# One decoder step on eight cores: queries' parts folded in one quad, rope products of two groups together, first rows by two k, final norm's rows fetched earlier, three stores

## Chip, cores and metric

The kernel runs on the 8 cores of one Trainium2 chip. Its time is the device time of the slowest core, in microseconds.

## The reference

One decoder layer with a final norm is computed in fp32, for 512 prompt rows and 8 samples of 4 rows each. Cut to what matters here:

```
h = RMSNorm(x);  z = h @ w_in          # q 512 | kv 256 | rope 64 | u 1024 | v 1024
q = RMSNorm(z_q) @ w_q_up              # 8 heads, 128 + 64 (rope)
q_abs = q_nope @ w_uk;  kv_c = RMSNorm(z_kv);  k_pe = rope(z_rope)
s = q_abs . kv_c + rope(q_pe) . k_pe   # causal softmax over latent rows, o = p @ kv_c
cm = gelu(u) * (tril(W_s) RMSNorm(gelu(v)) + b)
x += [RMSNorm(o @ w_uv) | RMSNorm(cm)] @ w_out
x += memory attention (4 heads, 256 memory rows):  RMSNorm(x) @ w_mem_q, @ w_mem_o
x += relu(RMSNorm(x) @ w_up)^2 @ w_down;  y = RMSNorm(x)
```

The outputs are y, the latent and rope rows, the memory keys and values, and the samples' v rows.

## The kernel before

Each core owns 64 prompt rows and one sample, and computes the latent keys of all 512 prompt rows for itself. Its activations stand as 3 groups of 32 rows (GR = 3, the third is the sample's 4 rows repeated). Weights come as a stream of 188 loads of 1 MB each (some smaller) in the order of `STREAM`, each into a slot of on-chip memory. SP issues all of them, in order (`load_weights`, issue at L402), and waits before each until the load that had the slot is used (semaphore `used`, counted by TensorE) or until the region is free. There are 9 slots at first; others open as regions of the mixer are no longer needed (`OPENS`).

TensorE's order is written out by hand, and so are those of the other engines, with waits on semaphores. An fp32 product of 128 rows by 512 columns shows as two records, each with a weight load. Where only 32 rows of output are wanted, four products go to the four column groups of the array, each with its own columns of weights (a quad, L1014, L1071): their four partial sums then stand in the four quarters of the partitions and are added later, or each quarter is another part of the columns.

The stages in order, with the lines that the change and the prediction touch:

- Latent keys: `kv_block` (L1001, L1005) multiplies four sets of rows, `x_blocks`, with the first weights. VectorE scales the rows first (`scale_chunk`, L726, `scale_sets`, L730). SP fetches the rows and the weights of block 0 at L404 to L408.
- Queries, low rank: `k_parts` (L1014) leaves four partial sums per group in quarters. VectorE takes them out (`q_low_parts`, L770), and `turn_parts` (L1022) adds the quarters and transposes at once: 12 products with the parts as weights and a folding matrix of 32 columns as moving operand. VectorE scales the outcome in three pieces (L773), ScalarE squares it (L535), VectorE sums (L776); L1117 gives the statistics.
- Values: `v_load` (L1034, L1038), eight calls, stand between the steps of the queries and keys as cover for the other engines.
- Queries up (L1126), transposes of keys (L1138, L1141) and queries (L1151, L1154), absorbed queries (L1163).
- Scores: `prompt_scores(g)` makes four groups, each two products over the latent (L1175) and one over the 64 rope rows (L1176) into one bank. VectorE adds the causal mask, takes the maximum and makes the bias (L817 to L819), ScalarE the exponential (L564).
- Past rows are transposed (L1197); then `u_load` (L1049), which waits for the Gelus of the values (`v_gelu`, L569).
- Mixer output (L1071), memory keys, queries and values (L1061, L1014); the memory queries go through `turn_parts` a second time (L1022 at 255 us), with `QMT` copied by ScalarE at L641.
- Feed-forward part: 64 loads up and 64 down (`whole`, L1071), three quads for each; rows are turned by four transposes (`turn_packed`, L1080).
- End: residual (L926), the final gain (`FG`, POOL L486 and VectorE L974), root (L500), scaling (ScalarE L698, VectorE L978), two stores by SP (L416, L418).

POOL fetches what is not in the stream, in its own order: constants, past rows, caches, and the final gain after the memory stage (L482, behind `used` of "mo"). The causal mask is a part of the constants `C`; it is last read at L817.

The order around the scores, before:

```
prompt_scores(0); prompt_scores(1); v_load(6)
prompt_scores(2); prompt_scores(3); v_load(7)
pe.wait_ge(ld_past, 16); pe.wait_ge(s_bias, 4); past_turn(0)
pe.wait_ge(v_gelu, 2);   u_load(0)
```

Of the kernel before, what the change touches and what calls it, by code (L numbers as in the profile page):

```python
# [14 lines left out]
P = 128  # L15
# [33 lines left out]
GR = 3  # L49
# [4 lines left out]
STREAM = (("kv", 4), ("q", 4), ("v", 2), ("qup", 4), ("v", 6), ("u", 8), ("out_c", 8), ("out_a", 8), ("mk", 2), ("mq", 4),  # L54
# [81 lines left out]
def trunk(nc, a, o):  # L136
    with ExitStack() as ctx:
# [58 lines left out]
        KRT = region("rope_t", [ROPE, SEQ + TW], 20992)  # L196

        ZQP = region("q_low_parts", [P, GR, NBLK], 62464)
        ZSQ = region("q_low_t_squares", [P, 4, RW], 87040)
# [6 lines left out]
        QPP = region("q_rope_prompt", [ROPE, HEADS * QP], 27264)  # L206
# [31 lines left out]
        QMP = region("mem_q_parts", [P, GR, NBLK], 99648)  # L238
        QMT = region("mem_q_t", [P, MH, RW], 133120)
# [10 lines left out]
        FG = region("final_gain_rows", [P, NBLK], 133120)  # L250
# [22 lines left out]
        ld_first = sem("loaded_first_weights")  # L273
# [73 lines left out]
        ZQ_T_BANK, Q_STAT_BANK, QUP_BANK = 3, 7, (4, 5, 6)  # L347
# [8 lines left out]
        MQ_BANK, MKT_BANK, QMT_BANK = (4, 2, 3), (2, 3), 5  # L356
# [9 lines left out]
        def _(sp):  # L366
# [37 lines left out]
            sp.dma_start(XR[:, 0, 0, :, :], a["x_blocks"][0][:, 0, :, :]).then_inc(ld_x[0], 16)  # L404
            sp.dma_start(raw(0)[:, 0:2, 0:KVW], a["w_kv"][0][:, 0:2, :]).then_inc(ld_first, 16)
            sp.dma_start(raw(0)[:, 2:4, 0:KVW], a["w_kv"][0][:, 2:4, :]).then_inc(landed(0)[0], 16)
# [8 lines left out]
            sp.wait_ge(y_act, 1)  # L415
            sp.dma_start(o["y"][:, 0, :], Y[:, 0, :]).then_inc(st_y, 16)  # L416
            sp.wait_ge(y_dve, 2)
            sp.dma_start(o["y"][:, 1:GR, :], Y[:, 1:GR, :]).then_inc(st_y, 16)  # L418
            sp.wait_ge(st_y, 32)

        @block.gpsimd
        def _(pool):
# [53 lines left out]
            pool.dma_start(CV[:, :, :], a["mem_v"]).then_inc(ld_cm, 16)  # L476
            for h in range(4):
# [3 lines left out]
            pool.wait_ge(used, until("mo"))  # L481
            pool.dma_start(FG[:, :], a["final_gain"]).then_inc(ld_fg, 16)  # L482
# [3 lines left out]
            ptt(Y[:, 0, :], X[:, 0, :], FG[:, :], ALU.mult).then_inc(y_gain, 1)  # L486

        @block.scalar
        def _(act):
# [16 lines left out]
            h = KD // 2  # L506
            act.wait_ge(ld_x[0], 16)
# [26 lines left out]
            act.wait_ge(qt_out, GR)  # L534
# [166 lines left out]
        def _(dve):  # L701
# [22 lines left out]
            def scale_chunk(i):  # L724
                k = slice(4 * i, 4 * i + 4)
                signal(tt(XC[:, k, :], XR[:, i, 0, :, :], wide(gain[:, k], 4, P), ALU.mult), x_scaled)  # L726
# [914 lines left out]
```

## Time and profile before

| what | value |
|---|---|
| runs shown, median (lowest to highest of 3) | 663.99 us (663.93 to 664.1) |
| profiled execution, its time | 663.81 us |
| span of its slowest core (7) | 662.2 us |
| spans of all cores | 655.7 to 662.2 us |
| TensorE busy | 643.8 us, 97% |
| VectorE, ScalarE, GpSimd busy | 94.2, 82.2, 24.9 us |
| bytes moved | 211.84 MB, mean 320 GB/s |
| chain that ended last | 91% TensorE, 6% DMA |

The span runs from the first to the last instruction of the slowest core; the time is a little longer. PE is TensorE's products, PEld its weight loads, DVE VectorE, ACT ScalarE, POOL GpSimd, SP the engine that issues the stream. A line such as L1071 can be a helper's, used by several stages. The chain is followed back from the last instruction, at each step to what released it.

### The profile page before, as it was taken

The page shows a single profiled execution, that of the slowest core. Times are in us where ns is not written, and L with a number is a line of the kernel's source. Part 1 is how long each engine was busy: PE and PEld are TensorE (multiplying, and loading weights), DVE is VectorE, ACT ScalarE, POOL GpSimd, SP SyncE. Part 2 cuts the span into 40 slices and gives each one's busy share as a digit, 9 for nine tenths or more (in the row PEclk, how much of TensorE's full clock was granted, in tenths as well). Part 3 has the DMA queues.
Part 4 walks back from the last instruction along what each step waited for, and adds up shares of the span by engine and source line. Part 5 has one row for each costly group of instructions (what it writes and reads, how often), then busy time and mean ns, then how long its engine had stood idle before and what let it go on. Part 6 is the DMA issues. An engine that isn't in the chain of part 4 may idle for free.

```text
span 662.2 us, 11553 instructions; the slowest of 8 cores (655.7 to 662.2 us)
## 1 busy us (share of the span) xinstructions
PE 643.8 (97%) x5426; PEld 251.2 (38%) x5426; DVE 94.2 (14%) x167; ACT 82.2 (12%) x161; POOL 24.9 (4%) x36
## 2 busy tenths in 40 slices
PE   5999999999999999999999999999999999999995
PEld 3663555466343435453323333333333232332221
DVE  2952122323215301022000000000000000000002
ACT  2302021442203100032001001010020000000001
POOL 0102201000003000000000000000000000000000
PEclk9999899999999999999999999999999999999999
DMA  8999999868999999979999999999999999999993
GB/s 225 332 339 289 304 330 329 307 228 260 316 325 338 345 342 342 330 266 301 319 350 347 348 344 322 339 345 344 350 333 336 341 345 348 332 334 341 346 343 143
DMA packets 33567, 211.84 MB, mean 320 GB/s; under 512 B 3676, under 2 KB 7776, under 8 KB 9584
## 3 DMA queue, kind: packets, MB, share of 16 engines
q1 hardware_dynamic: 31456, 199.77, 89.1%
q0 software_dynamic: 1824, 11.17, 5.1%
q8 instruction: 42, 0.69, 0.4%
q10 hardware_dynamic: 240, 0.17, 0.1%
q14 instruction: 5, 0.04, 0.0%
HBM read 209.96 MB, written 1.14 MB: 319 GB/s over the span
## 4 chain that ended last, share of the span: by engine, by line
PE 91%; DMA 6%; DVE 1%; ACT 0%; issue 0%; DVEq 0%
PE psum L1071 51%; PE psum L1061 8%; PE psum L1001 6%; DMA weights_raw<-in_w_stream 6%; PE psum L1034 5%; PE psum L1014 3%; PE psum L1049 2%; PE psum L1421 2%; PE psum L1080 2%; PE psum L1038 1%; PE psum L1126 1%; PE psum L1175 1%; PE psum L1262 1%; DMA gains_sb<-in_gains 1%; PE psum L1197 1%; PE psum L1022 1%
## 5 line engine op out<-in xcount | busy, mean ns | idle before, releaser
L1071 PE MATMUL psum<-weights_raw,acts_packed_t 128*32 128x512 f32 x696 | 79.0, 593 | 0.0
L1071 PE MATMUL psum<-weights_raw_after,acts_packed_t 128*32 128x512 f32 x648 | 72.9, 593 | 0.0
L1071 PE MATMUL psum<-weights_raw,hidden_t 128*32 128x512 f32 x600 | 68.2, 593 | 1.5 <-DMA weights_raw<-in_w_stream 1.4
L1071 PE MATMUL psum<-weights_raw_after,hidden_t 128*32 128x512 f32 x504 | 56.9, 593 | 1.5 <-DMA weights_raw_after<-in_w_stream 1.5
L926 DVE TENSOR_TENSOR x_rows<-x_rows,psum 128x512 f32<-128x512 f32 x6 | 4.1, 688 | 344.6 <-PE psum L1071 336.3
L1071 PEld LDWEIGHTS psum<-weights_raw,acts_packed_t 128*32 128x32 f32 x696 | 21.9, 110 | 48.9 <-issue 48.9
L1071 PEld LDWEIGHTS psum<-weights_raw_after,acts_packed_t 128*32 128x32 f32 x648 | 20.5, 110 | 46.8 <-issue 46.8
L1071 PEld LDWEIGHTS psum<-weights_raw,hidden_t 128*32 128x32 f32 x600 | 18.6, 110 | 47.3 <-issue 40.5
L1071 PEld LDWEIGHTS psum<-weights_raw_after,hidden_t 128*32 128x32 f32 x504 | 15.8, 110 | 40.1 <-issue 33.9
L504 ACT ACTIVATE square_junk<-x_rows 128x512 bf16<-128x512 f32 x9 | 5.7, 631 | 177.1 <-DVE x_rows L926 168.3
L1001 PE MATMUL psum<-weights_raw,x_sets_scaled 128*128 128x320 f32 x96 | 27.7, 444 | 0.0
L690 ACT ACTIVATE hidden_rows<-psum,row_stats 128x512 f32<-128x512 f32 x12 | 7.4, 686 | 127.4 <-PE psum L1071 127.4
L1071 PE MATMUL psum<-weights_raw_more,acts_packed_t 128*32 128x512 f32 x192 | 21.9, 593 | 0.0
L1001 PEld LDWEIGHTS psum<-weights_raw,x_sets_scaled 128*128 128x128 f32 x96 | 18.8, 197 | 8.0 <-issue 1.0
L1061 PE MATMUL psum<-weights_raw_after,mem_scaled 128*128 128x512 f32 x48 | 21.4, 598 | 0.0
L1034 PE MATMUL psum<-weights_raw,x_chunk_scaled 128*128 128x512 f32 x40 | 20.2, 650 | 0.0
L1001 PE MATMUL psum<-weights_raw,x_chunk_scaled 128*128 128x320 f32 x32 | 11.9, 523 | 7.7 <-DVE x_chunk_scaled L726 7.7
L1071 PE MATMUL psum<-weights_raw_mem,acts_packed_t 128*32 128x512 f32 x144 | 16.6, 593 | 0.0
L1071 PE MATMUL psum<-weights_raw_mem,hidden_t 128*32 128x512 f32 x144 | 16.5, 592 | 0.0
L1071 PE MATMUL psum<-weights_raw_more,hidden_t 128*32 128x512 f32 x144 | 16.5, 592 | 0.0
L486 POOL TENSOR_TENSOR y_rows<-x_rows,final_gain_rows 128x512 f32<-128x512 f32 x1 | 1.3, 1272 | 343.5 <-DVE x_rows L926 343.5
L1061 PE MATMUL psum<-weights_raw,mem_scaled 128*128 128x512 f32 x32 | 14.1, 595 | 0.0
(310 smaller groups left out, 585.7 us busy)
## 6 DMA issues: line engine op xcount, KB each, us to landing
weights_raw<-in_w_stream SPq DMA_DIRECT2D x75, 1024.0 KB, 23.2
weights_raw_after<-in_w_stream SPq DMA_DIRECT2D x55, 1024.0 KB, 23.4
weights_raw_more<-in_w_stream SPq DMA_DIRECT2D x22, 1024.0 KB, 21.8
weights_raw_mem<-in_w_stream SPq DMA_DIRECT2D x12, 1024.0 KB, 23.1
weights_raw_mixer<-in_w_stream SPq DMA_DIRECT2D x7, 1024.0 KB, 24.9
weights_raw_sums<-in_w_stream SPq DMA_DIRECT2D x7, 1024.0 KB, 21.5
x_blocks<-in_x_blocks SPq DMA_DIRECT2D x3, 1024.0 KB, 15.2
weights_raw<-in_w_qup SPq DMA_DIRECT2D x4, 768.0 KB, 10.4
```

The lines of the kernel that those rows point to most:

```text
L690: signal(run(HR[:, g, :], PSUM[:, UP_BANK[i % 2][g], :], ACT.Relu, scale=st("x3", g)), hr_out)
L1001: mm(PSUM[:, KV_BANK[m], 0:KVW], XO[:, m - 1, k, :] if m else XC[:, k, :], w[:, q, 0:KVW], start=k == 0, stop=k == KD - 1)
L1014: out = mm(PSUM[TW * j:TW * j + TW, banks[g], :], acts(TILES * i + j, g), w[:, j, :], start=first, stop=last)
L1022: last = mm(PSUM[:, bank, at:at + TW], t[:, g, P * c:P * c + P], FOLD[:, 0:TW], start=True, stop=True)
L1034: mm(PSUM[:, V_BANK[j], :], XC[:, k, :], w[:, 2 * q + j, :], start=k == 0, stop=k == KD - 1)
L1038: last = mm(PSUM[TW * j:TW * j + TW, VS_BANK, 0:VSW], XS[:, k, :], w[:, 2 * q + j // 2, VSW * (j % 2):VSW * (j % 2) + VSW], start=k == 0, ...
L1049: last = mm(PSUM[TW * j:TW * j + TW, U_BANK[g], 0:VSW], own(k, g), w[:, 2 * q + j // 2, VSW * (j % 2):VSW * (j % 2) + VSW], start=k == 0, ...
L1061: last = mm(PSUM[:, banks[mb], :], MEMX[:, k, P * mb:P * mb + P], w[:, q, :], start=k == 0, stop=k == KD - 1)
L1071: out = mm(PSUM[TW * j:TW * j + TW, banks[g], :], t[:, k, TW * g:TW * g + TW], w[:, j, :], start=first, stop=last)
L1080: last = tp(PSUM[:, bank, P * m:P * m + P], src[:, P * m:P * m + P], ident)
L1126: last = mm(PSUM[TW * j:TW * j + TW, QUP_BANK[g], 0:2 * QW], QT[:, k, TW * g:TW * g + TW], w[:, j, 0:2 * QW], start=k == 0, stop=k == QUP_ ...
L1421: out = mm(PSUM[TW * j:TW * j + TW, bank, :], t[:, k, TW * g:TW * g + TW], w[:, j, :], start=first, stop=last)
```

## The change

It has six parts. (1) The queries' partial sums are added by one quad (`fold_parts`: the folding matrix as weights, the parts as moving operand, 512 columns; the fourth product repeats the first group), VectorE copies the sum out, and four transposes turn it (`turn_folded`); a value load stands behind each, so that one value load moves from behind the up projection to ahead of it, and `STREAM` is ordered to suit. (2) The memory queries go the same way. (3) Rope keys and rope queries are copied to both halves of the partitions, and the scores of two groups are made together: four latent products, then two rope products, one in each half. The value load between the two pairs of groups now stands ahead of all scores. (4) The rows of the first block come two k at a time. (5) The final gain goes into the causal mask's place and is fetched behind the memory caches. (6) The output is stored in three pieces, one by ScalarE and two by SP.

```diff
@@ -51,7 +51,7 @@
-STREAM = (("kv", 4), ("q", 4), ("v", 2), ("qup", 4), ("v", 6), ("u", 8), ("out_c", 8), ("out_a", 8), ("mk", 2), ("mq", 4),
+STREAM = (("kv", 4), ("q", 4), ("v", 3), ("qup", 4), ("v", 5), ("u", 8), ("out_c", 8), ("out_a", 8), ("mk", 2), ("mq", 4),
@@ -203,7 +205,7 @@
-        QPP = region("q_rope_prompt", [ROPE, HEADS * QP], 27264)
+        QPP = region("q_rope_prompt", [P, HEADS * QP], 27264)
@@ -247,7 +250,8 @@
-        FG = region("final_gain_rows", [P, NBLK], 133120)
+
+        FG = C[:, C_CAUSAL:C_CAUSAL + NBLK]
@@ -401,8 +405,9 @@
-            sp.dma_start(XR[:, 0, 0, :, :], a["x_blocks"][0][:, 0, :, :]).then_inc(ld_x[0], 16)
+            sp.dma_start(XR[:, 0, 0, 0:2, :], a["x_blocks"][0][:, 0, 0:2, :]).then_inc(ld_x0, 16)
             sp.dma_start(raw(0)[:, 0:2, 0:KVW], a["w_kv"][0][:, 0:2, :]).then_inc(ld_first, 16)
+            sp.dma_start(XR[:, 0, 0, 2:4, :], a["x_blocks"][0][:, 0, 2:4, :]).then_inc(ld_x[0], 16)
@@ -412,11 +417,11 @@
-            sp.wait_ge(y_act, 1)
-            sp.dma_start(o["y"][:, 0, :], Y[:, 0, :]).then_inc(st_y, 16)
+            sp.wait_ge(y_dve, 1)
+            sp.dma_start(o["y"][:, 1, :], Y[:, 1, :]).then_inc(st_y, 16)
             sp.wait_ge(y_dve, 2)
-            sp.dma_start(o["y"][:, 1:GR, :], Y[:, 1:GR, :]).then_inc(st_y, 16)
-            sp.wait_ge(st_y, 32)
+            sp.dma_start(o["y"][:, 2, :], Y[:, 2, :]).then_inc(st_y, 16)
+            sp.wait_ge(st_y, 48)
@@ -474,16 +479,16 @@
+            pool.wait_ge(s_bias, 4)
+            pool.dma_start(FG, a["final_gain"]).then_inc(ld_fg, 16)
...
-            pool.wait_ge(used, until("mo"))
-            pool.dma_start(FG[:, :], a["final_gain"]).then_inc(ld_fg, 16)
...
-            ptt(Y[:, 0, :], X[:, 0, :], FG[:, :], ALU.mult).then_inc(y_gain, 1)
+            ptt(Y[:, 0, :], X[:, 0, :], FG, ALU.mult).then_inc(y_gain, 1)
@@ -531,9 +537,8 @@
-            act.wait_ge(qt_out, GR)
-            signal(run(ZSQ[:, :, :].rearrange("p c (g t) -> p g c t", g=GR),
-                       PSUM[:, ZQ_T_BANK, 0:GR * P].rearrange("p (g c t) -> p g c t", g=GR, c=4), ACT.Square), zq_sq)
+            act.wait_ge(qt_out, 1)
+            signal(run(ZSQ[:, :, :], tiles(ZQ_T_BANK, w=P)[:, :, 0:RW], ACT.Square), zq_sq)
@@ -637,8 +642,8 @@
-            act.wait_ge(qm_t, 1)
-            signal(nc.scalar.copy(QMT[:, :, :].rearrange("p j (g t) -> p j g t", g=GR), grouped(QMT_BANK)), qmt_out)
+            act.wait_ge(qm_t, 2)
+            signal(nc.scalar.copy(QMT[:, :, :], tiles(QMT_BANK, w=P)[:, :, 0:RW]), qmt_out)
@@ -696,6 +701,8 @@
+            act.wait_ge(y_act, 1)
+            act.dma_start(o["y"][:, 0, :], Y[:, 0, :]).then_inc(st_y, 16)
@@ -721,9 +728,9 @@
-            def scale_chunk(i):
-                k = slice(4 * i, 4 * i + 4)
-                signal(tt(XC[:, k, :], XR[:, i, 0, :, :], wide(gain[:, k], 4, P), ALU.mult), x_scaled)
+            def scale_chunk(i, first=0, end=4):
+                k = slice(4 * i + first, 4 * i + end)
+                signal(tt(XC[:, k, :], XR[:, i, 0, first:end, :], wide(gain[:, k], end - first, P), ALU.mult), x_scaled)
@@ -733,8 +740,10 @@
+            dve.wait_ge(ld_x0, 16)
+            scale_chunk(0, 0, 2)
             dve.wait_ge(ld_x[0], 16)
-            scale_chunk(0)
+            scale_chunk(0, 2, 4)
@@ -769,9 +778,9 @@
-            for g in range(GR):
-                signal(tt(QT[:, :, TW * g:TW * g + TW], tiles(ZQ_T_BANK, at=P * g), wide(G[:, GAINS["q"]:GAINS["q"] + 4], 4, TW),
-                          ALU.mult), qt_out)
+            signal(copy(ZQF[:, :], PSUM[:, ZQ_F_BANK, :]), zq_out)
+            dve.wait_ge(zq_t, 2)
+            signal(tt(QT[:, :, :], tiles(ZQ_T_BANK, w=P)[:, :, 0:RW], wide(G[:, GAINS["q"]:GAINS["q"] + 4], 4, RW), ALU.mult), qt_out)
@@ -788,15 +797,18 @@
-            signal(copy(KRT[:, 0:SEQ], PSUM[0:ROPE, KVT_BANK[2], :]), kv_t_dve)
+            for at in (0, ROPE):
+                signal(copy(KRT[at:at + ROPE, 0:SEQ], PSUM[0:ROPE, KVT_BANK[2], :]), kv_t_dve)
             for r in range(RT):
                 signal(copy(KT[:, r, SEQ:SEQ + TW], PSUM[:, KVT_BANK[3], TW * r:TW * r + TW]), kv_t_dve)
-            signal(copy(KRT[:, SEQ:SEQ + TW], PSUM[0:ROPE, KVT_BANK[3], TW * RT:TW * RT + TW]), kv_t_dve)
+            signal(copy(KRT[0:ROPE, SEQ:SEQ + TW], PSUM[0:ROPE, KVT_BANK[3], TW * RT:TW * RT + TW]), kv_t_dve)
...
-                signal(copy(heads(QPP[:, :].rearrange("p (h t) -> p h t", h=HEADS), m, 2), t[:, :, 0:2, :]), qp_out)
+                for odd, at in enumerate((0, ROPE)):
+                    signal(copy(heads(QPP[at:at + ROPE, :].rearrange("p (h t) -> p h t", h=HEADS), m, 2)[:, odd:4:2, :, :],
+                                t[:, odd:4:2, 0:2, :]), qp_out)
@@ -942,6 +954,8 @@
+            dve.wait_ge(qm_t, 1)
+            signal(copy(QMF[:, :], PSUM[:, QMF_BANK, :]), qm_out)
@@ -993,14 +1007,15 @@
-                    pe.wait_ge(x_scaled, m + 1 if i == 0 else 5 + 2 * i)
+                    pe.wait_ge(x_scaled, (m + 2 if m else 1) if i == 0 else 6 + 2 * i)
...
+                            pe.wait_ge(x_scaled, 2)
...
-                pe.wait_ge(x_scaled, 5)
+                pe.wait_ge(x_scaled, 6)
@@ -1014,12 +1029,17 @@
-            def turn_parts(t, bank, s):
-
-                for g in range(GR):
-                    for c in range(4):
-                        at = P * g + TW * c
-                        last = mm(PSUM[:, bank, at:at + TW], t[:, g, P * c:P * c + P], FOLD[:, 0:TW], start=True, stop=True)
+            def fold_parts(t, bank, s):
+
+
+                for tile in range(TILES):
+                    last = mm(PSUM[TW * tile:TW * tile + TW, bank, :], FOLD[:, 0:TW], t[:, tile % GR, :], start=True, stop=True)
+                last.then_inc(s, 1)
+
+            def turn_folded(t, bank, s):
+
+                for c in range(4):
+                    last = tp(PSUM[:, bank, P * c:P * c + P], t[:, P * c:P * c + P], ident)
@@ -1109,8 +1129,11 @@
-            turn_parts(ZQP, ZQ_T_BANK, zq_t)
+            fold_parts(ZQP, ZQ_F_BANK, zq_t)
             v_load(1)
+            pe.wait_ge(zq_out, GR + 1)
+            turn_folded(ZQF, ZQ_T_BANK, zq_t)
+            v_load(2)
@@ -1126,7 +1149,7 @@
-            v_load(2)
+            v_load(3)
@@ -1153,37 +1176,37 @@
-            v_load(4)
+            v_load(5)
 
             pe.wait_ge(qn_out, 2)
-            pe.wait_ge(qp_out, 4)
+            pe.wait_ge(qp_out, 6)
...
-            v_load(5)
+            v_load(6)
...
-            def prompt_scores(g):
-                w = slice(P * g, P * g + P)
-                out = PSUM[:, SCORE_BANK[g], :]
-                for r in range(RT):
-                    mm(out, QAP[:, r, w], KT[:, r, 0:SEQ], start=r == 0, stop=False)
-                mm(out, QPP[:, w], KRT[:, 0:SEQ], start=False, stop=True).then_inc(scored, 1)
+            def prompt_scores(*groups):
+
+                for g in groups:
+                    for r in range(RT):
+                        mm(PSUM[:, SCORE_BANK[g], :], QAP[:, r, P * g:P * g + P], KT[:, r, 0:SEQ], start=r == 0, stop=False)
+
+                for g, at in zip(groups, (0, ROPE)):
+                    mm(PSUM[:, SCORE_BANK[g], :], QPP[at:at + ROPE, P * g:P * g + P], KRT[at:at + ROPE, 0:SEQ],
+                       start=False, stop=True).then_inc(scored, 1)
...
-                          KT[:, part, SEQ:SEQ + TS] if part < RT else KRT[:, SEQ:SEQ + TS], start=part == 0, stop=part == RT)
+                          KT[:, part, SEQ:SEQ + TS] if part < RT else KRT[0:ROPE, SEQ:SEQ + TS], start=part == 0, stop=part == RT)
             last.then_inc(sn, 1)
-            prompt_scores(0)
-            prompt_scores(1)
-            v_load(6)
-            prompt_scores(2)
-            prompt_scores(3)
+            prompt_scores(0, 1)
+            prompt_scores(2, 3)
@@ -1357,8 +1380,10 @@
-            turn_parts(QMP, QMT_BANK, qm_t)
+            fold_parts(QMP, QMF_BANK, qm_t)
             mem_load("mv", 1, MV_BANK)
+            pe.wait_ge(qm_out, GR + 1)
+            turn_folded(QMF, QMT_BANK, qm_t)
...

```

The remaining hunks name the new banks, regions and the semaphore `ld_x0`, and raise counts that are waited for.

## Rows read from the trace of the kernel before

**Rows 1.** Cores: span, mean granted TensorE clock.

```profile
core 2: 660.4 us, clock 0.997
...
core 4: 655.7 us, clock 0.997
...
core 7: 662.2 us, clock 0.995
```

**Rows 2.** Windows of core 7: us, busy by engine, PEclk, DMA share, GB/s.

```profile
122.00:152.50 30.50, 30.04 (x397) 18.30 (x399) 11.33 (x27) 14.39 (x29) 0.56 (x1) 1.00 0.65 228
...
285.00:307.50 22.50, 22.14 (x167) 9.68 (x169) 4.99 (x12) 4.72 (x14) 0.00 (x0) 1.00 0.77 263
307.50:640.00 332.50, 330.56 (x3030) 99.92 (x3022) 3.54 (x6) 17.53 (x30) 0.59 (x1) 1.00 1.00 340
```

**Rows 3.** Waits of TensorE on core 7: us in total, times, longest.

```profile
PE psum L1071 <- DMA weights_raw_after<-in_w_stream: 1.5, 4, 0.9
PE psum L1071 <- DMA weights_raw<-in_w_stream: 1.4, 3, 0.6
```

**Rows 4.** Chain of waits, one line of core 4, then core 7.

```profile
291.13 0.76 DVE mem_v_rows L958
...
295.77 0.76 DVE mem_v_rows L958
```

**Rows 5.** Timeline, first us of core 7: start, us, instruction, idle before.

```profile
6.89 0.69 DVE L726 TENSOR_TENSOR x_chunk_scaled<-x_blocks,gains_sb 128x512 f32<-128x512 f32 x1 [5.79 <-DMA gains_sb<-in_gains]
...
7.70 0.50 PEld L1001 LDWEIGHTS psum<-weights_raw,x_chunk_scaled 128*128 128x128 f32 x2 [7.70 <-DMA weights_raw<-in_w_kv]
```

**Rows 6.** Chain of waits of core 7: start, us, group.

```profile
65.87 2.79 PE psum L1022 x24
68.67 5.21 PE psum L1034 x8
...
82.85 3.63 PE psum L1034 x8
...
248.49 7.06 PE psum L1061 x16
255.56 2.60 PE psum L1022 x24
...
316.83 41.34 PE psum L1071 x384
358.17 0.59 PE psum L1080 x4
```

**Rows 7.** Window behind the narrow products, columns as in rows 2.

```profile
68.47:71.90 3.43, 3.43 (x6) 1.48 (x6) 1.50 (x4) 0.49 (x1) 0.00 (x0) 0.51 1.00 333
```

**Rows 8.** Chain of waits around the scores, core 7.

```profile
121.71 1.91 PE psum L1175 x4
123.62 1.05 PE psum L1176 x2
...
130.77 2.73 PE psum L1049 x48
```

**Rows 9.** Timeline behind the last scores, VectorE and ScalarE.

```profile
126.16 0.15 DVE L819 TENSOR_SCALAR row_stats<-row_stats 128x1 f32<-128x1 f32 x1
...
127.18 1.28 ACT L569 ACT_TABLE_LOAD   x1
...
129.38 1.27 ACT L569 ACTIVATE v_rows<-psum,row_stats 128x512 f32<-128x512 f32 x2 [0.91 <-PE psum L1038]
```

**Rows 10.** DMA issues: KB, median us to landing.

```profile
final_gain_rows<-in_final_gain POOLq DMA_DIRECT2D x1, 256.0 KB, 8.9
```

**Rows 11.** Timeline of the end: VectorE's scaling, SP's first store.

```profile
657.53 0.88 DVE L978 TENSOR_SCALAR y_rows<-y_rows,row_stats 128x512 f32<-128x512 f32 x2
...
658.27 0.35 SPq L416 DMA_DIRECT2D out_y<-y_rows  x1
```

**Rows 12.** Window of the stores' data, columns as in rows 2.

```profile
659.13:661.05 1.92, 0.00 (x0) 0.00 (x0) 0.00 (x0) 0.00 (x0) 0.00 (x0) 0.50 1.02 399
```

More of the change, by code:

```diff
@@ L195, in trunk @@
         KT = region("latent_t", [P, RT, SEQ + TW], 16640)
-        KRT = region("rope_t", [ROPE, SEQ + TW], 20992)
+        KRT = region("rope_t", [P, SEQ + TW], 20992)
         ZQP = region("q_low_parts", [P, GR, NBLK], 62464)
+        ZQF = region("q_low_rows", [P, NBLK], 68608)
         ZSQ = region("q_low_t_squares", [P, 4, RW], 87040)
@@ L238, in trunk @@
         QMP = region("mem_q_parts", [P, GR, NBLK], 99648)
+        QMF = region("mem_q_rows", [P, NBLK], 103744)
         QMT = region("mem_q_t", [P, MH, RW], 133120)
@@ L272, in trunk @@
         ld_w = [sem(f"loaded_weights{s}") for s in range(SLOTS)]
-        ld_first = sem("loaded_first_weights")
+        ld_first, ld_x0 = sem("loaded_first_weights"), sem("loaded_x_chunk_first_two")
         used, grp = sem("weight_load_used"), sem("row_group_multiplied")
@@ L346, in trunk @@
         V_BANK, VS_BANK, VS_FOLD_BANK = (0, 1), 2, 2
-        ZQ_T_BANK, Q_STAT_BANK, QUP_BANK = 3, 7, (4, 5, 6)
+        ZQ_F_BANK, ZQ_T_BANK, Q_STAT_BANK, QUP_BANK = 6, 3, 7, (4, 5, 6)
         KVT_BANK, QN_BANK, QR_BANK, QABS_BANK = (3, 4, 5, 7), (6, 3), (4, 5), ((7, 6), (3, 4))
@@ L355, in trunk @@
         MK_BANK, MV_BANK, X2_BANK, X2_FOLD_BANK = (6, 7), (0, 1), (2, 3, 1), 5
-        MQ_BANK, MKT_BANK, QMT_BANK = (4, 2, 3), (2, 3), 5
+        MQ_BANK, MKT_BANK, QMF_BANK, QMT_BANK = (4, 2, 3), (2, 3), 4, 5
         MS_BANK, PMT_BANK, OM_BANK, MO_BANK = (6, 7), (2, 3), (4, 2), (5, 6, 7)
@@ L506, in _ @@
             h = KD // 2
+            act.wait_ge(ld_x0, 16)
             act.wait_ge(ld_x[0], 16)
@@ L973, in _ @@
                 dve.wait_ge(r_add, 3 * GR + g + 1)
-                signal(tt(Y[:, g, :], X[:, g, :], FG[:, :], ALU.mult), dve_steps)
+                signal(tt(Y[:, g, :], X[:, g, :], FG, ALU.mult), dve_steps)
             invert(st("x4", n=GR), "x4")
@@ L1120, in _ @@
             pe.wait_ge(kv_out, SETS)
-            pe.wait_ge(qt_out, GR)
+            pe.wait_ge(qt_out, 1)
             for k in range(QUP_LOADS):
@@ L1143, in _ @@
             last.then_inc(kv_t, 1)
-            v_load(3)
+            v_load(4)
             pe.wait_ge(q_roped, 2)
             pe.wait_ge(kv_t_act, RT)
-            pe.wait_ge(kv_t_dve, 4)
+            pe.wait_ge(kv_t_dve, 5)
             for m in range(2):
```

## Prediction

> **What bounds the kernel now.** I read the cores first: 655.7 to 662.2 us, core 7 the slowest, core 2 next [rows 1]. The profiled execution took 663.81 us: core 7's span of 662.19 and 1.62 around it; the median of the runs is 663.99, 0.18 above. The sum below is made against 663.81.
>
> Next, core 7 in three stretches [rows 2]. TensorE is busy nearly throughout, so its time is the path up to about 307 us. The transfers are not: their share is 0.65 between 122 and 152.5 us and 0.77 between 285 and 307.5, because a weight slot is free only when TensorE has used the load in it. From 307.5 us on the share is 1.00 at 340 GB/s, and TensorE starts to wait: 2.9 us in seven waits for weights [rows 3], 1.9 of them before 640 us, as the difference of stretch and busy time in rows 2 tells. The waits have no other entry for streamed weights. So there are two regimes. Before 307 us TensorE paces the transfers; after it the transfers pace the end, from the moment at which they were last let go. Time saved on TensorE before 307 us should therefore reach the end whole, though the end is bound by transfers, as long as some of the 0.23 x 22.5 = 5.2 us of idle transfer time is left. The cores bear this out: the last memory load is done at 291.13 us on core 4 and at 295.77 on core 7 [rows 4], 4.6 apart, and their spans are 6.5 apart.
>
> **First rows by two.** TensorE's first product waits for two things that end together: VectorE scales four k by 7.58 us, and the first weights let the weight load go at 7.70 [rows 5]. Now two k of rows are ahead of the first weights in SP's queue, so 128 KB fewer; in the 6.8 us that the whole beginning takes, a few tenths. The scaling of 0.69 is halved to some 0.4. I take 0.4 (bounds: nothing, if the gains, on another queue, still land when they do; 0.7, if both gains add). The second half of the rows is needed only behind the four records of the first two k, and it lands about when the first weights did before; SP's added issue delays nothing that TensorE waits for, since later transfers queue behind these bytes anyway.
>
> **Queries' parts in one quad.** Before, 24 records with 32 columns each take 2.79 us and stand alone on TensorE [rows 6]. After: four products of 512 columns side by side. In the feed-forward part 384 such records, which are 48 quads of four products with two records each, take 41.34 us, 0.86 a quad; four transposes there take 0.59 [rows 6]. So 1.45 for 2.79: **1.34 saved**. If the four did not run side by side they would cost 3.4 and the step would lose 1.2; but 32-column products in four column groups are just what the 48 quads are, so I take 0.86. The new copy on VectorE (128x512; an operation of that size took 0.69 [rows 5]) lies under a value load, whose eight large products alone take 3.63 [rows 6]. Scaling, squares and sums behind the transposes, three operations of about that size, some 2 us, lie under the next one: a third value load now stands ahead of the queries' up projection. If that cover were gone, the copy would cost 0.7 and the other three 2.
>
> In the memory stage the same 24 records take 2.60 us [rows 6]. There the quad also pays an entry into the 32-column form, and the next memory load an entry back, 0.19 each (the eight products of a value load take 3.63 after such a change, 8 x 0.43 = 3.44 without); the transposes need none, 0.44. So 0.86 + 0.38 + 0.44 = 1.68: **0.9 saved**. The copy lies under a memory load of 7.06 [rows 6].
>
> **The clock behind those records.** On core 7 the granted clock is 0.51, the 1.2 GHz level, from 68.5 to 71.9 us [rows 7], right behind the 24 narrow records; the value load's eight products there take 5.21 instead of 3.63 [rows 6]: 1.6 us. Core 2 has a mean clock of 0.997 against core 7's 0.995 [rows 1] and paid nothing. With a dense quad in place of the narrow records I expect no such fall: **1.6 on core 7, nothing on core 2**.
>
> **Rope products.** A group's scores are 1.91 + 1.05 us, four times [rows 8], 11.84. Each piece has 0.43 per record and 0.19 for the change of form. Two groups together: eight records and one entry, 3.63; then two rope products, in the upper and lower 64 rows, to different banks. Side by side they cost 1.05 a pair, one after the other 1.91. No row of before has two row groups at once; nearest are the column groups that do run side by side [rows 6], so I take 1.05: 2 x 4.68 = 9.36, **2.5 saved** (0.8 if serial). The Trainium skill, "TensorE: Matmul & The Clock Gate", Part 3, has four row tiles at 3.07 times one; by that an estimated 1.12 a pair before the entry would cost 0.5 of this. No run here shows it yet.
>
> But a wait takes part of it. Groups 2 and 3 are now scored together, without the value load between 1 and 2 to spread them, and VectorE needs some 1.6 us a group. Before, the last scores ended at 124.67; ScalarE began its Gelu table load at 127.18, 2.5 later, 1.28 long, then waited for the values; its two Gelus take 1.27 [rows 8, 9], and TensorE begins the first u load at 130.77, 6.1 after the scores, which waits for both. Now the table load begins at 2.5 + 1.6 = 4.1, the Gelus end at 4.1 + 1.28 + 1.27 and some hundredths, 6.7. **0.6 lost**, so 1.9 net. If the rope products are serial, group 2 ends 0.9 earlier and there is no stall.
>
> The doubled key copy on VectorE (64x512, 0.7 us more, as in rows 5) and the split query copies (shorter) lie under value loads of 3.63 and more. No weights were waited for ahead of the feed-forward part [rows 3], so the new order of the stream costs nothing; if a value load came late, its wait would stand on TensorE whole.
>
> **Final norm's rows.** Their 256 KB [rows 10] were fetched right after the memory stage, in the stretch at share 1.00 and 340 GB/s: 0.77 us of the queue that sets the end. Now they go on POOL's queue behind the memory caches at about 200 us. Its added issue stands ahead of the scaling of the memory rows, which waits for ScalarE's squares of the same rows (L620) anyway; the bytes shorten the idle 5.2 us, which with the 0.9 of the memory stage leaves some 3.5. **0.8 saved**; nothing if POOL's transfer falls where TensorE would wait.
>
> **Three stores.** SP's first store waits for ScalarE and is issued at 658.27, though VectorE's first part is done halfway between 657.53 and 658.41, at 658.0 [rows 11]. The data then flow without a break from 659.13 to 661.05 [rows 12], so the end follows the first issue, not the last. That could go out at some 658.05, so 0.2 earlier: **0.2 saved** (bounds: 0.2 lost, if the third queue slows the last landing; 0.5).
>
> **Sum.** Core 7: 0.4 + 1.34 + 1.6 + 1.9 + 0.9 + 0.77 + 0.2 = 7.1, span 655.1. Core 2, without the clock and with 0.3 at the start: 5.4, span 655.0. With 1.62 around it: **656.7 us**.
>
> **Rivals.**
> *Serial rope products.* Column groups speak against it. 0.8 for 1.9: 657.8. Chance 0.12.
> *The clock still falls once on the slowest core*, behind the score pairs, where VectorE's lateness makes TensorE stop, or behind the transposes. For: it fell in before after narrow records. Against: denser work. One fall is 1.6: 658.3. The Trainium skill, "TensorE: Matmul & The Clock Gate", Part 4, says that transposes do not count as busy for the clock, which speaks against exchanging products for them; the trace has transposes of 0.59 inside the feed-forward part and no fall there [rows 2, 6]. Chance 0.15.
> *The transfers hide TensorE's savings*: if the stream, not TensorE, set the pace at 122 and 285 us. Then only the 0.8 and 0.2 are left: 662.8, and TensorE's waits in the tail grow from 2.9 to some 8. Against: rows 2 and 4. Chance 0.06.
> *Slower:* the clock falls again and again in the new short pieces (quads, transposes, pairs, with a stop between them). Each costs 1.6; from five falls on the slowest core it is slower than before: 656.7 + 8 = 664.7. Against: between 122 and 152.5 us TensorE turns and transposes in short pieces, with stops, at a granted clock of 1.00 [rows 2]. Chance 0.03.
> *The change does not do what it says in the first part*, the gains bounding the start and the stores gaining nothing: 657.3, with a second, larger stall behind the Gelus up to 659. Chance 0.06.
>
> **Numbers.** My forecast 0.58; the rest as above. The range takes in the upper savings (0.3 at the start, 0.3 at the stores, a core spread of about one) below, and serial products with one fall (659.5) and a microsecond of spread between cores above: 654.5 to 660.3. A measurement can tell 0.2%, 1.3 us, from no change: faster than 662.7 are all cases but the hidden and the slower one, 0.91; same 0.06; slower 0.03.
>
> **What would show it.** Right: the q and memory folds at some 0.9 + 0.6 us on TensorE; rope products of two groups starting within hundredths; a new wait of 0.6 of the first u load for the Gelus; clock 1.00 behind the fold; share still under 0.9 around 285 to 300 us; tail waits near 2; an end 7 us earlier. Wrong: tail waits grown by as much as TensorE saved (hidden stream); pairs 0.43 or more apart (serial); a stretch at 0.5 behind the transposes.

## The result, and the profile after

The changed kernel takes 659.55 us, the median of its ten runs, where the kernel before had 663.99; the ratio to the kernel before is 0.9927, with a 95% interval of 0.9908 to 0.9946: 4.8 us of 664 less (3.6 to 6.1). Forecast were 7.1 less. Four of the ten took 685 to 688 us, with two or more cores at a lower granted clock, and are left out of the ratio; the other six took 657.84 to 659.60.

The cores (span, mean granted TensorE clock):

```profile
core 3: 651.6 us, clock 0.997
core 4: 652.1 us, clock 0.996
...
core 6: 657.2 us, clock 0.997
core 7: 657.9 us, clock 0.998
```

Core 7 is again the slowest, 4.3 us earlier than in [rows 1], and its clock no longer stands out. The mean of the eight spans went from 658.7 to 654.9, 3.8 less, one profiled execution against another.

Windows of core 7 (columns as in [rows 2]), then the one behind the queries' fold that answers to [rows 7]:

```profile
122.00:152.50 30.50, 29.51 (x491) 20.06 (x487) 9.52 (x23) 13.74 (x28) 0.56 (x1) 1.00 0.83 261
285.00:307.50 22.50, 22.14 (x187) 9.18 (x189) 5.64 (x9) 5.42 (x12) 0.00 (x0) 1.00 0.88 268
307.50:640.00 332.50, 328.44 (x3010) 98.19 (x3002) 0.18 (x1) 14.81 (x25) 0.00 (x0) 1.00 1.00 339
68.00:72.00 4.00, 4.00 (x27) 1.83 (x26) 0.56 (x1) 0.22 (x1) 0.54 (x1) 1.00 0.99 334
```

The share of the transfers rose from 0.65 to 0.83 and from 0.77 to 0.88 (0.84 and 0.89 when the windows are moved with the work, by 6.35 and 6.84 us): TensorE lets the stream go sooner, and there is still idle transfer time before 307 us. Behind the fold the clock is 1.00, where it had been 0.51. The window holds the four transposes at 70.5 us too. By the Trainium skill's rule on transposes ("TensorE: Matmul & The Clock Gate", Part 4) a fall behind them was a rival; this trace shows none.

Waits of TensorE on core 7 (total us, times, longest):

```profile
PE psum L1016 <- DMA weights_raw<-in_w_kv: 5.6, 2, 5.0
PE psum L1091 <- DMA weights_raw<-in_w_stream: 2.4, 4, 0.7
...
PE psum L1091 <- DMA weights_raw_after<-in_w_stream: 1.0, 2, 0.8
PE psum L1069 <- ACT v_rows L574: 0.5, 1, 0.5
...
PE psum L1091 <- DMA weights_raw_sums<-in_w_stream: 0.4, 1, 0.4
...
PE psum L1091 <- DMA weights_raw_mem<-in_w_stream: 0.3, 1, 0.3
PE psum L1091 <- DMA weights_raw_more<-in_w_stream: 0.2, 1, 0.2
```

The five entries of streamed weights in the last part make 4.3 us; before they were 2.9 [rows 3], and I expected about 2. L1069 is the forecast new wait of the first u load for ScalarE's Gelus, 0.5.

Chain of waits of core 7: queries' fold, the scores and what follows them, memory fold.

```profile
65.08 0.86 PE psum L1036 x8
65.93 3.63 PE psum L1054 x8
...
108.89 3.63 PE psum L1198 x8
112.52 1.06 PE psum L1201 x4
113.58 3.63 PE psum L1198 x8
117.21 1.11 PE psum L1201 x4
...
122.28 1.28 ACT L574
123.57 1.28 ACT v_rows L574 x2
124.89 2.80 PE psum L1069 x48
...
249.76 1.00 PE psum L1036 x8
250.76 7.06 PE psum L1081 x16
```

The quad takes 0.86 for 24 records of 2.79 [rows 6], and the value load behind it 3.63 for 5.21. The scores take 3.63 + 1.06 + 3.63 + 1.11 = 9.43 for 11.84 [rows 8]: two rope products of 1.05 each are done in 1.06, so they run side by side. (The prediction's estimate by the Trainium skill, "TensorE: Matmul & The Clock Gate", Part 3, was 1.12 a pair before the entry of 0.19, so 1.31 with it; the trace's 1.06 and 1.11 hold that entry.) From the end of the last scores, 118.32, to the first u load, 124.89, are 6.6 us; before, 6.1.

The stages, in the mean of the eight cores and on core 7, each stage's length after minus before, worked out from the times in the two traces at which TensorE finishes with a load and at which a load lands. Loads of the stream are counted from 0; the last value load is load 19, the last u load 27, the last memory load 55, and the feed-forward part has loads 60 to 187:

```
                                             mean      core 7   forecast for core 7
start to the end of the kv stage            +0.08      -0.79        -0.4
q stage to the last value load              -4.34      -5.61        -5.44  (fold, clock, pairs)
last value load to last u load              +0.62      +0.61        +0.6
last u load to last memory load             -1.05      -1.05        -0.9
last memory load to landing of load 80      -0.39      +1.12        -0.77  (final norm's rows)
load 80 to landing of load 187, the last    +1.26      +1.54         0
landing of load 187 to the end              +0.06      -0.10        -0.2   (stores)
sum                                         -3.76      -4.28        -7.1
```

TensorE is 4.7 us ahead by the last memory load in the mean, and 6.8 on core 7. Behind that point the mean loses 0.9, core 7 2.6. The experiments look there. Three of the eighteen runs fell on a chip that granted the whole clock; for the other fifteen, on four chips, the cores of both kernels were granted a mean of only 0.88 to 0.95 in the traces and the medians are 708 to 738 us, so that from these I use the stages of the trace, and draw nothing from a total.

### The profile page after: what moved, and what is told of

It reads as the page before. It is cut to its first block, busy times and chain, and to the rows that moved or that the text cites. A ratio compares the mean times of both kernels' runs of the same rounds, so it can differ in the third digit from the quotient of the medians.

```text
span 657.9 us, 11513 instructions; the slowest of 8 cores (651.6 to 657.9 us)
## 1 busy us (share of the span) xinstructions
PE 639.5 (97%) x5402; PEld 246.1 (37%) x5402; DVE 96.6 (15%) x171; ACT 82.3 (13%) x161; POOL 24.9 (4%) x36
## 4 chain that ended last, share of the span: by engine, by line
PE 86%; DMA 11%; DVE 1%; ACT 1%; SPq 0%; issue 0%; DVEq 0%
PE psum L1091 47%; PE psum L1081 8%; PE psum L1016 6%; DMA weights_raw_mem<-in_w_stream 5%; DMA weights_raw<-in_w_stream 5%; PE psum L1054 4%; PE psum L1029 3%; PE psum L1069 3%; PE psum L1446 2%; PE psum L1100 2%; PE psum L1149 1%; PE psum L1198 1%; PE psum L1285 1%; PE psum L1058 1%; DMA weights_raw<-in_w_kv 1%; PE psum L1220 1%
## 5 line engine op out<-in xcount | busy, mean ns | idle before, releaser
L1054 PE MATMUL psum<-weights_raw,x_chunk_scaled 128*128 128x512 f32 x40 | 18.3, 601 | 0.0
```

Of the source, the lines that this page charges most:

```text
L1054: mm(PSUM[:, V_BANK[j], :], XC[:, k, :], w[:, 2 * q + j, :], start=k == 0, stop=k == KD - 1)
```

## The experiments

**First rows alone.** The edit is the start of the change, with its waits:

```diff
-            sp.dma_start(XR[:, 0, 0, :, :], a["x_blocks"][0][:, 0, :, :]).then_inc(ld_x[0], 16)
+            sp.dma_start(XR[:, 0, 0, 0:2, :], a["x_blocks"][0][:, 0, 0:2, :]).then_inc(ld_x0, 16)
             sp.dma_start(raw(0)[:, 0:2, 0:KVW], a["w_kv"][0][:, 0:2, :]).then_inc(ld_first, 16)
+            sp.dma_start(XR[:, 0, 0, 2:4, :], a["x_blocks"][0][:, 0, 2:4, :]).then_inc(ld_x[0], 16)
```

> The kernel before with the first rows by two k alone. By the prediction's sum 0.4 us less (bounds 0 and 0.7). By the trace of the changed kernel, where the first product starts 0.7 to 1 us earlier but the key and value stage ends where it did, nothing: within 0.4 us of the kernel before, with the gain given back in waits of TensorE at L1012 to L1018 in the first 20 us. A rival in which the start costs something would show 0.5 us or more on top, in the mean of the eight spans (658.75 us before).

The median was 713.28 us beside 711.77, at a mean clock of 0.93. The first product comes at 5.88 us in the mean of the cores; in the three kernels beside it, without this edit, at 6.80 to 6.91. The kv stage ends at 52.33, in those at 52.12 to 52.80. So the 0.9 us are given back within the stage, as in the changed kernel, where the first product comes at 5.66 instead of 6.69 in the mean and the stage ends at 48.74 instead of 48.66. What eats them is seen most plainly on core 4, where the first product itself gained nothing. Timeline of the kernel before, TensorE and then VectorE:

```profile
5.42 4.44 PE L1001 MATMUL psum<-weights_raw,x_chunk_scaled 128*128 128x320 f32 x8 [5.42 <-DMA weights_raw<-in_w_kv]
...
17.30 2.42 PE L1001 MATMUL psum<-weights_raw,x_chunk_scaled 128*128 128x320 f32 x8 [0.31 <-DMA weights_raw<-in_w_kv]
```

```profile
10.09 1.29 DVE L730 TENSOR_TENSOR x_sets_scaled<-x_blocks,gains_sb 128x512 f32<-128x512 f32 x2 [1.05 <-DMA x_blocks<-in_x_blocks]
```

And the same two views of the changed kernel:

```profile
5.78 3.93 PE L1016 MATMUL psum<-weights_raw,x_chunk_scaled 128*128 128x320 f32 x8 [5.78 <-DMA weights_raw<-in_w_kv]
...
18.12 2.39 PE L1016 MATMUL psum<-weights_raw,x_chunk_scaled 128*128 128x320 f32 x8 [1.09 <-DVE x_sets_scaled L737]
```

```profile
11.03 1.29 DVE L737 TENSOR_TENSOR x_sets_scaled<-x_blocks,gains_sb 128x512 f32<-128x512 f32 x2 [1.80 <-DMA x_blocks<-in_x_blocks]
```

VectorE gets the later rows 0.9 us later there, its scaling of the next block is late by as much, and TensorE waits 1.09 for it where it had waited 0.31 for weights. Core 4 is near one end: this scaling starts 0.97 later on core 0 and 0.68 sooner on core 5, and 0.25 later in the mean of the cores (11.63 for 11.38); in the kernel with this edit alone it starts at 11.65, in the three beside it at 11.24 to 11.46. So TensorE starts sooner, but the rows that it needs next come no sooner. That the added transfer ahead of those rows makes them late is read from the order of SP's queue, not tried.

**The final norm's rows alone.**

```diff
-            pool.wait_ge(used, until("mo"))
-            pool.dma_start(FG[:, :], a["final_gain"]).then_inc(ld_fg, 16)
+            pool.wait_ge(s_bias, 4)
+            pool.dma_start(FG, a["final_gain"]).then_inc(ld_fg, 16)
```

> The kernel before with the move of the final norm's rows alone. If the transfers of each core have a rate of their own and the idle 5 us of the stretch before 307 us are free, 0.77 us less (mean span 658.0). If the cores share a rate, so that what one core leaves idle another one uses, the bytes only change their place: 0 to 0.3 us less. If the earlier fetch delays the mixer's weights, 0.5 us more.

711.89 beside 711.77, which tells nothing at this clock. In the trace load 80 lands 23.35 us behind the last memory load in the mean, in the three kernels beside it 24.36 to 24.58: 1.1 us. Between kernels that differ in the rest of the change too, the same distance shortens by less, old place to new: 24.47 to 24.08 in the first traces, 25.06 and 25.20 to 24.92 on the chip with the whole clock, 24.33 to 24.15 and 23.99 to 23.77 on two more. So the 0.77 has 1.1 against it in the one trace where the rows alone differ, at a clock of 0.93, and 0.1 to 0.4 elsewhere; what the move is worth at the whole clock isn't shown.

**TensorE's part alone** (both folds, the pairs, the order of value loads; the diff is that of the change without its start, rows and stores).

> The kernel before with both folds, the rope pairs and the order of value loads, without start, rows and stores. TensorE should finish the last memory load 4.9 us earlier in the mean of the cores, as in the changed kernel (288.3 against 293.0 us). If that passes whole, the mean span is 4.9 less (653.9 us) and the kernel beats the changed one; if the transfers keep a part, as the changed kernel's tail suggests (its mean span is 3.8 less, 0.2 of that from the stores), 3.6 less (655.1 us).

708.15 beside 711.77, at a clock of 0.93. The same kernel on another chip:

> The kernel before with both folds, the rope pairs and the order of value loads, without start, rows and stores, again, where the clock is granted whole. TensorE should finish the last memory load 4.9 us earlier in the mean of the cores, as in the changed kernel. If that passes whole, the mean span is 4.9 less (653.9 us) and the kernel is about 1 us ahead of the changed one; if the transfers keep a part, as the changed kernel's tail suggests, 3.6 less (655.1 us).

Here the clock was whole. The ratio to the kernel before is 0.9935 (0.9910 to 0.9959), about what the whole change had on the first chip. The mean span over the cores at the whole clock is 659.58 where the kernel before has 663.56 on that chip, 4.0 less, with some 0.65 of uncertainty. Of the two numbers expected, 4.9 lies outside of that and 3.6 inside. But TensorE's last memory load is done at 288.54, only 4.5 ahead of the first chip's trace of before (there is no trace of before on this one), and 4.5 lies inside. So most of TensorE's saving arrives; whether all of it does, this run leaves open. This part alone gives about what the whole change gives.

**Rope pairs alone, with the value load kept between the pairs.**

```diff
-            prompt_scores(0)
-            prompt_scores(1)
+            prompt_scores(0, 1)
             v_load(6)
-            prompt_scores(2)
-            prompt_scores(3)
+            prompt_scores(2, 3)
```

> The kernel before with the rope pairs alone, the value load kept between the two pairs, so that VectorE has its time and the first u load has no new wait. TensorE saves 2.5 us at the last value load and 2.5 at the last memory load, in every core. If it passes whole the mean span is 2.5 less (656.2 us); if the transfers keep a quarter, 1.9 less (656.9); if they hide it, nothing.

712.35 beside 711.77, undecided at this clock. Its chain of waits on core 0:

```profile
110.71 3.63 PE psum L1179 x8
114.34 1.06 PE psum L1182 x4
115.40 3.63 PE psum L1038 x8
...
120.03 3.63 PE psum L1179 x8
123.66 1.11 PE psum L1182 x4
...
130.02 1.27 ACT v_rows L570 x2
...
131.33 2.80 PE psum L1053 x48
```

The pairs take the same 9.43 us in all. But the u load's wait is here too, against what I expected: from the end of the scores, 124.77, to 131.33 is again 6.6. It comes from scoring groups 2 and 3 together, which leaves VectorE two groups behind the last scores, not from the load taken from between the pairs.

**The changed kernel with the rows fetched at the old place.**

```diff
-            pool.wait_ge(s_bias, 4)
-            pool.dma_start(FG, a["final_gain"]).then_inc(ld_fg, 16)
+            pool.wait_ge(used, until("mo"))
+            pool.dma_start(FG[:, :], a["final_gain"]).then_inc(ld_fg, 16)
```

> The changed kernel with the final norm's rows fetched at the old place again. If the move gained its 0.77 us, the mean span is that much above the changed kernel's 654.8 us (655.6). If the cores share a rate and the bytes only changed their place, 654.8 within 0.3. If the early fetch cost the tail something, 0.5 or more below (654.3).

Its mean span is 660.9 (a die is cores 0 to 3 or 4 to 7; the seven at the whole clock have means of 659.9 to 662.8), on the chip of the second run of TensorE's part alone. The changed kernel itself has no run there, so the rows can't be priced this way. But it differs from TensorE's part alone by start and stores only, and it is not faster: 1.3 more, with about 1 of uncertainty. That the two cost something is thus a rival to the view that they give nothing; no stage of the two traces shows where (start 49.04 and 48.80, from the last landing to the end 10.22 and 10.26).

**Eight more quads at the queries' fold** (the same four products nine times).

```diff
-            fold_parts(ZQP, ZQ_F_BANK, zq_t)
+            fold_parts(ZQP, ZQ_F_BANK, zq_t, 9)
```

> The changed kernel with the queries' quad done nine times instead of once: eight quads of 0.86, so 6.9 us more of TensorE ahead of 122 us and nothing else. If TensorE's time there passes whole, the mean span is 6.9 above the changed kernel's 654.8 us (661.7). If the transfers keep about a quarter, 5.2 above (660.0). If the tail is bound by transfers that TensorE's pace does not move, less than 2 above.

Timeline of TensorE on core 7, then two of the cores:

```profile
64.85 7.91 PE L1037 MATMUL psum<-q_low_parts,consts_sb 128*32 128x512 f32 x72
```

```profile
core 2: 665.8 us, clock 0.996
...
core 7: 670.5 us, clock 0.996
```

The last value load is 6.87 us later against the end of the kv stage. The mean span is 667.7, 6.8 above the 660.9 of the run before it on this chip, with some 1.2 of uncertainty: in the mean of the cores, time added to TensorE ahead of 307 us passes to the end whole, and a quarter kept (5.2) is outside. The two also differ in the rows' place; if the new one gains something, the quads cost that much more than 6.8, and a kept quarter is still outside. By the time, which goes by the slowest core, the step is 5.9, from 666.3 to 672.2, medians of two and four executions.

**Four more on the tail.** The first is the changed kernel as a control, the second has the memory fold nine times, the third leaves out most bytes of three loads (so that one product is made of older weights), the fourth opens a slot later:

```diff
+                elif load in AT["out_a"][0:3]:
+                    sp.dma_start(raw(load)[0:16, :, :], a["w_stream"][stream_row(load)][0:16, :, :]).then_inc(landed(load)[0], 16)
```

```diff
-         76: (MEM_SLOT + 1,), 77: (ONCE_SLOT + 1,)}
+         76: (MEM_SLOT + 1,), 79: (ONCE_SLOT + 1,)}
```

> The changed kernel itself, as the control for the runs beside it on the same chip. About 4 to 5 us below the kernel before, as at first; its last memory load is done 4.7 us earlier in the mean of the cores than before, its last streamed load lands 3.8 us earlier.

> The changed kernel with the memory stage's quad done nine times: 6.9 us more of TensorE about 45 us ahead of the last memory load. If TensorE's time ahead of 307 us passes whole, the mean span is 6.9 above the control. If the transfers have fallen behind by then and use the time to catch up, clearly less: 3 to 5.

> The changed kernel with seven eighths of the bytes of the first three of the eight loads of the second output product left out (2.6 MB, some 8 us of transfers at 340 GB/s; that product's sums are then made of older weights). If TensorE lets the stream go at 307 us and what is ahead of that doesn't matter, as my prediction had it, the last streamed load lands where it did, behind the last memory load by the same 356 us, and the span is the control's within 0.5. If the stream carries a backlog over that point, load 74 lands 2 us or more earlier behind the memory stage, and the end comes 2 to 4 us earlier.

> The changed kernel with the slot that waits for the memory values' store opened at load 79 instead of 77, so that loads 77 and 78 take the next slots of the ring. If the wait for that store is what keeps the cores apart in the tail, the late cores issue load 77 some 1.7 us earlier and the slowest core ends 1 to 1.5 us earlier than the control's; the others stay. If the tail is a matter of the rate alone, no difference (within 0.3).

The clock was 0.91 to 0.92 here: 711.38, 719.39, 710.70 and 710.74 beside 716.46. Load 80 lands 24.32, 24.37, 23.89 and 24.33 us behind the last memory load. But load 74 had landed 1.6 to 2.0 ahead of that point in all four: TensorE was so slow that the stream had nothing to catch up, so the last two can't tell their theories apart. The memory fold nine times takes 8.0 more than its control, where 6.9 were expected, but each scatters by some 5 us. On a further chip the clock was 0.89, and load 74 again landed ahead of that point (732.75, 733.05, 732.78 beside 736.16):

> The changed kernel itself, as the control for the two runs beside it where the clock is granted whole: 4 to 5 us below the kernel before.

> The changed kernel with seven eighths of the bytes of the first three of the eight loads of the second output product left out (2.6 MB, some 8 us of transfers at 340 GB/s; that product's sums are then made of older weights), where the clock is granted whole. If TensorE lets the stream go at 307 us and what is ahead of that doesn't matter, the last streamed load lands where it did, behind the last memory load by the same time, and the span is the control's within 0.5. If the stream carries a backlog over that point, load 74 lands 2 us or more earlier behind the memory stage, and the end comes 2 to 4 us earlier.

> The changed kernel with the slot that waits for the memory values' store opened at load 79 instead of 77, where the clock is granted whole. If the wait for that store is what keeps the cores apart in the tail, the late cores issue load 77 some 1.7 us earlier and the slowest core ends 1 to 1.5 us earlier than the control's; the others stay. If the tail is a matter of the rate alone, no difference (within 0.3).

Taken over all traces they do show one thing. Load 74 lands between 2.0 us ahead of the last memory load and 4.9 behind it (the eight quads at whole clock), and load 80 still lands 23.4 to 25.2 behind it. Most of what the stream is late by at load 74 is gone by load 80.

**Both kernels on one chip.**

> The kernel before, for its trace beside the changed kernel's on one chip. Its streamed loads 80 to 187 land over 331.0 us in the mean of the cores in the first trace. If the changed kernel's longer tail (332.3) belongs to the chip and the hour, the two kernels' tails agree here within 0.4 us; if the change lengthens it, they differ by 1 us or more.

> The changed kernel beside the kernel before on one chip: last memory load 4.7 us earlier, load 80 lands 5.1 us earlier in the mean of the cores. If the tail from there on depends on the chip and the hour only, the mean span is 5.1 us less; if the change lengthens it, 3.8 us less.

715.18 and 710.55 beside 715.62, at a clock of 0.92. Loads 80 to 187 take 335.6 us in the copy of before and 335.9 in the changed kernel, at a share of the transfers of 0.98 to 1.00 from 400 to 600 us. On a chip at 0.89:

> The kernel before, for its trace beside the changed kernel's on one chip, once more in the hope of a whole clock. If the tail from load 80 to load 187 belongs to the chip and the hour, the two kernels' tails agree here within 0.4 us; if the change lengthens it, they differ by 1 us or more.

> The changed kernel beside the kernel before on one chip: last memory load 4.7 us earlier, load 80 lands 5.1 us earlier in the mean of the cores. If the tail from there on depends on the chip and the hour only, the mean span is 5.1 us less; if the change lengthens it, 3.8 us less.

738.45 and 731.82 beside 736.98; 343.1 and 343.2, but there TensorE, not the transfers, paced the tail too: its waits of this part are under 0.1 us besides the final fold's 1.8. The first pair is what counts. At whole clock the same loads take 335.6 (TensorE's part alone), 335.9 (rows at the old place) and 337.7 (eight quads) on one chip, 331.0 and 332.3 in the first traces. Windows of core 7 of the changed kernel, TensorE's part alone, and the eight quads:

```profile
400.00:600.00 200.00, 200.00 (x1850) 60.78 (x1844) 0.00 (x0) 7.87 (x13) 0.00 (x0) 1.00 1.00 340
```

```profile
400.00:600.00 200.00, 198.97 (x1832) 60.27 (x1828) 0.00 (x0) 7.87 (x13) 0.00 (x0) 1.00 1.00 338
```

```profile
400.00:600.00 200.00, 198.06 (x1820) 59.97 (x1816) 0.00 (x0) 9.06 (x15) 0.00 (x0) 1.00 1.00 335
```

The share is 1.00 in all three and the rate 340, 338 and 335 GB/s, in a stretch whose code and bytes are the same. From load 80 on the code and bytes are the same in the kernels of 335.6 and 337.7 us too, on one chip, and they are 2.1 apart. The 1.3 us by which the tail grew in the first two traces are within what it does by itself. That the change has no part in it was tested only at a lower clock.

## Why the prediction was right and wrong

**Right: TensorE's terms.** Fold 0.86, pairs 1.06 and 1.11, clock 1.00 behind the fold, the new wait 0.5, the memory fold 1.00 and then 0.44 of transposes: without the clock falls, 3.91 (the q stage to the last value load on cores 0 to 5) - 0.60 + 1.05 = 4.36 us against 1.34 + 2.5 - 0.6 + 0.9 = 4.14. Cores 6 and 7 saved another 1.7 for the clock that no longer falls, where I had 1.6. None of the rivals on TensorE's side came (serial rope products, falls that stay or multiply). That the transfers hide the savings did not come either: core 7's waits for streamed weights grew by 1.4 us while TensorE gained 6.8, and the eight quads passed whole in the mean.

**Wrong: three small terms on the transfers.** The start has 0.4 and gave nothing in the mean (core 5 gained 1.48 and core 7 0.79, the other six lost 0.1 to 0.8). The step that failed is "SP's added issue delays nothing that TensorE waits for": the later rows came 0.25 later in the mean, though TensorE began 1.0 sooner, and on core 4 it waited 1.09 for them in the second block. The final norm's rows have 0.77, and the stretch that they left, with the rest of the change, is 0.39 shorter. The stores have 0.2 and gave nothing: on average the first is issued 0.51 us behind the start of VectorE's scaling instead of 0.75 and the last lands at 3.98 instead of 4.11, but the program ends 4.72 behind that start instead of 4.67. "The end follows the first issue, not the last" failed; the lower bound, 0.2 lost, was the nearer one.

**Wrong, and the largest: the sum was made on one core, as if its tail were given.** The step that failed is "time saved on TensorE before 307 us should therefore reach the end whole", as used for core 7: I took what follows the last memory load there as a fixed length, less 0.77 and 0.2. It became 2.6 longer where I had 1.0 shorter, so that of TensorE's 6.8 the end got 4.3. My support was that cores 4 and 7 were 4.6 apart at the last memory load and 6.5 at the end; the 1.9 by which they drift apart behind it were the warning. Two cores of the changed kernel show how that goes. SP's queue, core 3 and then core 7 (the first load behind the memory stage, and load 77):

```profile
287.65 0.33 SPq L406 DMA_DIRECT2D weights_raw_more<-in_w_stream  x1
...
294.06 0.33 SPq L406 DMA_DIRECT2D weights_raw_once<-in_w_stream  x1
```

```profile
288.93 0.33 SPq L406 DMA_DIRECT2D weights_raw_more<-in_w_stream  x1
...
297.93 0.33 SPq L406 DMA_DIRECT2D weights_raw_once<-in_w_stream  x1
```

They leave the memory stage 1.3 us apart, issue load 77 3.9 apart, and end 6.3 apart (651.6 and 657.9). Ahead of load 77 SP waits for the store of the memory values: 5.6 us on core 3 and 8.1 on core 7, which had 7.0 before; this wait grew by the 1.1 that the stretch to load 80 lost there, though on core 6 it grew by 2.1 for the same loss. Who is late changes from run to run. Spans of the changed kernel, cores 0 to 7, in three more executions:

```
653.5 656.6  656.3 653.0  654.2 657.8  651.5 655.7   mean 654.8
651.6 655.7  657.7 653.5  656.8 652.8  651.5 655.8   mean 654.4
651.5 655.7  653.0 657.4  657.7 653.2  656.6 652.5   mean 654.7
```

In each of the pairs (0,1), (2,3), (4,5), (6,7) of these three one core ends 3 to 4.5 us behind the other, not always the same one, while the mean stays within 0.4. Over all eight executions with the whole clock on every core the two of a pair end 0.7 to 5.2 apart, the mean lies between 654.4 and 654.9, and core 7 is last in one: the profiled one, where core 6 is only 0.7 ahead of it and both are late, so that a trade between neighbours does not explain its place there. The order within a pair stands early: in 19 of the 20 pairs of the five traces at the whole clock, the core that ends the kv stage later (by 0.5 to 3.1 us) also ends later, and in the last the two end level; by the landing of load 80 they are 1.7 to 4.8 apart. So a core's lead over its neighbour does not belong to it. The slowest span is the mean of the cores and 1.6 to 3.5 us for whoever is last, and the 1.6 us of clock that only cores 6 and 7 got back are worth 0.4 in the mean. The Trainium skill, "HBM Reference", Specifications (TRN2), says that the two cores of a domain share its bandwidth; pairs of an early and a late core fit that, but no run here has one core of a pair stream alone. Whether the late core is held by the store that SP waits for, or both by the rate itself, stays open: the two runs on it were at a lower clock.

By the mean the account closes within a rest. TensorE's 4.36, and 0.4 for the two cores' clock, less the 0.1 of the start, are the 4.7; with 0.4 up to load 80, 5.1; less 1.3 for the tail, 3.8. The 1.3 are the rest: they are not shown to come from the change, and their cause stays open.

## What to carry to other kernels

Where eight cores stream at share 1.00, make the sum for the mean of the cores, and add what the last one usually lies behind it (here 1.6 to 3.5 us); a gain that only one core has is worth its part of the mean. Time on the engine that lets a throttled stream go can reach the end even where the end waits for transfers: 6.9 us added there came out as 6.8 in the mean. But bytes that are moved to another place in a full queue, or split so that an issue is added ahead of others, are to be followed to the next thing that waits for them before they are counted as saved.

## What the runs showed of the hardware

Two products of 64 rows each, in the upper and the lower half of the array and to different banks, take 1.06 to 1.11 us where one takes 1.05.

With a full queue a core moved 335 to 341 GB/s at share 1.00 in traces of the same stretch, by chip and by run: 331.0 to 337.7 us for the same 107 loads.

On chips that granted less, the mean clock went by pairs of cores: in one execution of the changed kernel cores 0 and 1 had 0.911 and 709 us, cores 2 to 5 had 0.953 to 0.954 and 680 to 683, cores 6 and 7 had 0.912 and 704 to 705.
